# Third and fourth block sums by accumulating transfers in all pairs, and a distance table built in two halves

### What is the reference?

```python
def _swiglu(x, wg, wu, wd):                 # x 256x1024, wg and wu 1024x2816, wd 2816x1024
    return (jax.nn.silu(x @ wg) * (x @ wu)) @ wd
...
    h = _swiglu(_rmsnorm(x, g[0]), ffn_w_gate[l, 0], ffn_w_up[l, 0], ffn_w_down[l, 0])
    x = x + 0.5 * _rmsnorm(h, g[1])
...
    dist = t_loc + BLK - s_loc
    valid = (dist >= 0) & (dist < WINDOW)
    sc = sc - slopes[:, :, None, None] * dist.astype(jnp.float32)
    sc = jnp.where(mask[None, :, None, None], sc, NEG)
```

### What does the change do?

The third sum (T3, in `b_12`) and the fourth sum (T4) of every pair are made by GpSimd's accumulating DMA; before, VectorE made both of pair 0 and the fourth of pair 1. T4 is made in `b_21` in all pairs; in pairs 0 and 1 it was made in `t_2`. The loads of `b_21` for pairs 1 and 2 wait for the split of the units 15 and 27. The distance table for the attention is built in two halves of four heads, the second behind the transfers of pair 0 of FFN1.

```diff
-VECTOR_SUMS = ((0, Q_T1), (0, Q_T2), (0, Q_T3), (0, Q_T4), (1, Q_T1), (1, Q_T2), (1, Q_T4), (2, Q_T1), (2, Q_T2))
+VECTOR_SUMS = ((0, Q_T1), (0, Q_T2), (1, Q_T1), (1, Q_T2), (2, Q_T1), (2, Q_T2))
-        quad_src = {Q_B21: b_21, Q_B11: b_11, Q_T1: t_1, Q_T2: t_2, Q_T3: b_12, Q_B22: b_22}
+        quad_src = {Q_B21: b_21, Q_B11: b_11, Q_T1: t_1, Q_T2: t_2, Q_T3: b_12, Q_B22: b_22, Q_T4: b_21}
-            return quad_src[q] if q != Q_T4 else (b_21 if p == 2 else t_2)
+            return quad_src[q]
@@ def t3_count(s, p):
-            return 16 * (2 * SEVEN.index(s) + p)
+            return 16 * (3 * SEVEN.index(s) + p + 1)
@@ load_seven(s), SyncE
-                sp.wait_ge(sum_ok, sum_count(s, 0, Q_T4))
+                sp.wait_ge(raw_done, n + 16)
                 block(3, 1)
...
                 sp.wait_ge(raw_done, n + 22)
                 block(0, 2)
                 half_chunk(37, 10, 0)
-                sp.wait_ge(sum_ok, sum_count(s, 1, Q_T4))
+                sp.wait_ge(raw_done, n + 28)
                 block(3, 2)
@@ quad_hi(n), ScalarE
-                        act.wait_ge(t4_landed, 16 * (SEVEN.index(s) + 1))
+                        act.wait_ge(t4_landed, t3_count(s, p))
@@ seven(s), VectorE
-                def sum_third(p):
-                    dve.wait_ge(sum_ok, sum_count(s, p, Q_T1))
-                    dve.tensor_tensor(b_12, b_12, b_22, ALU.add).then_inc(sum_ok, 1)
-                def sum_fourth(p):
-                    dve.wait_ge(quad_landed[2], 32 * (pair_no(s, p) + 1))
-                    dve.wait_ge(raw_done, n + (12, 24)[p])
-                    dve.tensor_tensor(t_2, t_2, b_21, ALU.add).then_inc(sum_ok, 1)
...
                 sum_second(0)
-                sum_third(0)
...
                 lo(12)
-                sum_fourth(0)
...
                 lo(24)
-                sum_fourth(1)
@@ GpSimd
-            for h in range(SWA_HQ):
...
-            a.then_inc(bias_built, 1)
+            def alibi_heads(first, last):
+                for h in range(first, last):
...
+                a.then_inc(bias_built, 1)
-            def add_blocks(s):
+            def add_blocks(s, between=None):
                 n = BASE[s]
-                for p in (1, 2):
+                for p in range(3):
                     pool.wait_ge(sum_ok, sum_count(s, p, Q_T1))
                     pool.wait_ge(quad_landed[1], 32 * (pair_no(s, p) + 1))
                     pool.dma_start(b_12, b_22, accum_op=ALU.add).then_inc(t3_landed, 16)
-                pool.wait_ge(sum_ok, sum_count(s, 2, Q_T2))
-                pool.wait_ge(raw_done, n + 29)
-                pool.dma_start(b_21, t_2, accum_op=ALU.add).then_inc(t4_landed, 16)
-            add_blocks(FFN1)
+                    pool.wait_ge(sum_ok, sum_count(s, p, Q_T2))
+                    pool.wait_ge(raw_done, n + (9, 20, 29)[p])
+                    pool.dma_start(b_21, t_2, accum_op=ALU.add).then_inc(t4_landed, 16)
+                    if between and p == 0:
+                        between(SWA_HQ // 2, SWA_HQ)
+            alibi_heads(0, SWA_HQ // 2)
+            add_blocks(FFN1, alibi_heads)
```

More of the change, by code:

```diff
@@ L2768, in _ @@
             split(n + 7)
-            dve.wait_ge(bias_built, 1)
+            dve.wait_ge(bias_built, 2)
             dve.wait_ge(misc_landed, 32)
@@ L2979, in _ @@
             link(pool.tensor_copy(dist, dist_i))
-            for h in range(SWA_HQ):
[L2981 to L2989, removed]
-            a.then_inc(bias_built, 1)
-            def add_blocks(s):
+            def alibi_heads(first, last):
+                for h in range(first, last):
+                    slope = 2.0 ** (-8.0 * (h + 1) / SWA_HQ)
+                    b0, b1 = alibi[:, h, 0:P], alibi[:, h, P:3 * P]
+                    link(pool.tensor_scalar(alibi[:, h, :], dist, -slope, None, ALU.mult))
+                    link(pool.affine_select(out=b1, in_=b1, compare_op=ALU.is_ge, fill=NEG, base=P,
+                                            pattern=[[-1, 2 * P]], channel_multiplier=1))
+                    pool.affine_select(out=b0, in_=b0, compare_op=ALU.is_ge, fill=NEG, base=0,
+                                       pattern=[[-1, P]], channel_multiplier=1)
+                    a = pool.affine_select(out=b1, in_=b1, compare_op=ALU.is_ge, fill=NEG, base=-1,
+                                           pattern=[[1, 2 * P]], channel_multiplier=-1)
+                a.then_inc(bias_built, 1)
+            def add_blocks(s, between=None):
                 n = BASE[s]
-                for p in (1, 2):
+                for p in range(3):
                     pool.wait_ge(sum_ok, sum_count(s, p, Q_T1))
```

### What does the profiler show before the change?

How to read it: one execution, slowest core, us unless ns; L and a number is a source line. 1 busy time by engine, 2 the same in 40 slices (tenths; PEclk the granted TensorE clock), 3 DMA queues, 4 the chain that set the end, 5 groups by cost and what they waited for, 6 DMA issues and landing times. The chain is left out here.

```text
span 1272.3 us, 17142 instructions
## 1 busy us (share of the span) xinstructions
PE 1254.9 (99%) x6759; PEld 1032.7 (81%) x6759; DVE 971.4 (76%) x989; ACT 743.1 (58%) x922; POOL 154.3 (12%) x132
## 2 busy tenths in 40 slices
PE   8999999999999999999999999999999999999998
PEld 7887788888778888877788887888888887788886
DVE  4487786554799896766898887897976687898895
ACT  4344555444756665756755676565667655755663
POOL 3000099000393000020000000000000200000000
PEclk9999999999999999999999999999999999999999
DMA  9997386556387665572668475865763544578562
GB/s 333 361 402 251 132 281 228 186 188 215 114 291 251 204 189 189 188 206 67 221 211 266 164 214 165 308 206 181 216 200 131 168 149 133 183 247 265 199 171 78
DMA packets 154299, 265.51 MB, mean 209 GB/s; under 512 B 9528, under 2 KB 94836, under 8 KB 152692
## 3 DMA queue, kind: packets, MB, share of 16 engines
q1 hardware_dynamic: 149504, 243.28, 55.9%
q0 software_dynamic: 4352, 21.06, 6.6%
q10 hardware_dynamic: 372, 0.19, 0.1%
HBM read 248.73 MB, written 1.05 MB: 196 GB/s over the span
## 5 line engine op out<-in xcount | busy, mean ns | idle before, releaser
L2172 DVE TENSOR_TENSOR w_lo<-raw,w_hi 128x2048 fp32r<-128x2048 f32 x147 | 340.9, 2324 | 71.7 <-ACT w_hi L1560 71.4
L1560 ACT ACTIVATE w_hi<-raw 128x2048 fp32r<-128x2048 f32 x147 | 280.1, 1910 | 66.2 <-PE ps L763 30.9
L761 PE MATMUL ps<-xT_pair,w_hi 128*128 128x256 f32 x368 | 108.3, 294 | 0.2 <-DVE xT_pair L2561 0.2
L762 PE MATMUL ps<-xT_pair,w_hi 128*128 128x256 f32 x368 | 104.8, 285 | 0.0
L763 PE MATMUL ps<-xT_pair,w_lo 128*128 128x256 f32 x368 | 104.7, 284 | 0.0
L939 PE MATMUL ps<-w_hi,xT_pair 128*128 128x512 f32 x256 | 101.2, 395 | 0.0
L940 PE MATMUL ps<-w_hi,xT_pair 128*128 128x512 f32 x256 | 99.8, 390 | 0.0
L2172 DVE TENSOR_TENSOR w_lo<-arena,w_hi 128x2048 fp32r<-128x2048 f32 x36 | 82.3, 2285 | 10.5 <-ACT w_hi L1756 10.5
L2998 POOL DMA_DIRECT2D arena<-arena x8 | 7.0, 870 | 632.7 <-DVE tmp L2417 632.7
L761 PEld LDWEIGHTS ps<-xT_pair,w_hi 128*128 128x128 f32 x368 | 71.0, 193 | 13.9 <-issue 12.3
L1756 ACT ACTIVATE w_hi<-arena 128x2048 fp32r<-128x2048 f32 x36 | 68.8, 1912 | 19.7 <-PE ps L999 12.9
(11 more groups left out here) (347 smaller groups left out, 2819.4 us busy)
## 6 DMA issues: line engine op xcount, KB each, us to landing
raw<-in_ffn_w_down SPq DMA_DIRECT2D x88, 512.0 KB, 4.5
arena<-in_ffn_w_up SPq DMA_DIRECT2D x48, 512.0 KB, 5.6
raw<-in_ffn_w_in SPq DMA_DIRECT2D x44, 512.0 KB, 4.6
raw<-in_ffn_w_gate SPq DMA_DIRECT2D x40, 512.0 KB, 3.9
raw<-in_ffn_w_up SPq DMA_DIRECT2D x40, 512.0 KB, 5.0
raw<-in_conv_w_in SPq DMA_DIRECT2D x24, 512.0 KB, 9.4
arena<-in_ffn_w_gate SPq DMA_DIRECT2D x24, 512.0 KB, 4.6
rows<-in_ffn_w_gate SPq DMA_DIRECT2D x24, 512.0 KB, 6.2
```

The costliest lines, as they stand in the source:

```text
L761: pe.matmul(o, a_hi, b_lo, start=first, stop=False, skip_group_check=True)
L762: pe.matmul(o, a_hi, b_hi, start=False, stop=False, skip_group_check=True)
L1560: act.activation(w_hi[:, slot_of(n), :], raw[:, raw_slot(n), :], ACT.Copy).then_inc(hi_ready, 1)
L2172: dve.tensor_tensor(w_lo[:, slot_of(n), :], source(n), w_hi[:, slot_of(n), :].bitcast(F32), ALU.subtract).then_inc(raw_done, 1)
```

### What were the times without the change?

| | |
|---|---|
| time, median of 3 (lowest, highest) | 1273.91 us (1272.44, 1274.10) |
| profiled execution: time, span | 1274.0 us, 1272.3 us |
| PE busy | 1254.9 us, 99% of the span |
| DVE busy | 971.4 us, 76% |
| ACT busy | 743.1 us, 58% |
| POOL busy | 154.3 us, 12% |
| granted TensorE clock, mean | 0.998 |
| DMA, mean | 209 GB/s |

### Faster or slower?

The edit cost 1.7% of the run time.

The changed kernel takes 1295.07 us (median of 4, 1294.31 to 1296.06), beside 1273.22 us for the kernel before (median of 4): 1.0171 times as long, 95% interval 1.0156 to 1.0186, so it is 21.9 us longer, a rise of 1.7%. The profiled execution took 1295.33 us, its span is 1293.6 us, 21.3 us longer than that of before.

A forecast was written before the change was run, and what follows sets the result against it. TensorE, busy 99% of the span, was taken to bound the kernel. Four stages at 7.5 us make 30 us, less 1 us given back: 1302.5 us predicted, range 1295 to 1310, slower 0.94.

The forecast's parts named there:

- the twelve VectorE sums lie beside the path: In the four seven-product stages, the sums taken from VectorE, about 2.3 us each, can give back only about 1 us.
- the load starts when unit 27 is split: Between pairs 1 and 2, the b_21 load for unit 28 starts at 1202.5; before, it was issued at 1194.25.
- a relieved VectorE does not bring the split forward: Unit 27's split follows ScalarE's copy, which waits for TensorE; were it 7 us earlier, the time would be 1273.
- TensorE took unit 28 at 1203.40: Start of unit 28 in the trace of before, from which the standstill of about 7.2 us was counted.
- forecast stall of 7.2 us: TensorE stands still before unit 28 in each of four stages, until ScalarE's copy ends at 1210.6.
- the landing: Load of unit 28: second half issued about 0.5 us later, lands 5.0 to 6.8 us after that, near 1208.7.
- The low part of unit 28 ends perhaps 0.3 us late: In each of four stages, unit 28's low part also ends late, perhaps 0.3 us on top of the 7.2 us.
- the new transfers and the split table cost nothing: Accumulating transfers, 7.5 to 10 us to landing, are issued over 10 us before their copies; first table half ends near unit 8.

The follow-up runs named there:

- the late load alone: Kernel before with one wait moved: the load of b_21 for pair 2 waits until unit 27 is split; 1297.67 us, 1.0196 times before.

### Why was the prediction right in its cause and wrong in its size?

The main cause of the 21.9 us: in the changed kernel the fourth sum of pair 1 (unit 27) lies in the buffer b_21, and the very next unit, 28, is loaded into that buffer; its load can't start before unit 27 is split (its low part made, so that the buffer is free). TensorE stands still for it in each of four stages, 14.3 us in all, and then is held up by engines that no longer run ahead, 10.0 us in all; two gains of 1.5 us each, elsewhere in the trace, stand against this. With this one wait put into the kernel before and nothing else changed, the time rose to 1297.67 us; with this one sum put back on VectorE in the changed kernel, it fell to 1271.28 us.

The prediction said slower, 1302.5 us within 1295 to 1310, by this mechanism. It came out at 1295.07 us, at the lower edge. The rise was forecast at 28.6 us and measured at 21.9 us. That the time still touches the range is luck: the stall was put 3.6 us a stage too long, and what follows it 2.2 us too short. The rise is 1.7%; if a change has to reach 2% to be called slower, the outcome was "same", which the prediction gave 0.03.

**That the twelve VectorE sums lie beside the path, worth about 1 us:** right. 27.1 us of VectorE's busy time went, and one gain came of it: TensorE's wait of 1.2 us in FFN1 is gone, 1.5 us when the matmuls of the two traces are compared one by one.

**That the load starts when unit 27 is split, and that a relieved VectorE does not bring the split forward:** right. Split done at 1217.68, load issued at 1217.71; TensorE started unit 27 at 1218.62, 0.9 us later, as before (1202.46 and 1203.40).

**That TensorE took unit 28 at 1203.40 in the trace of before:** this is the step that failed. The row at 1203.40 is the start of unit 27. Both units read `xT_pair`, and the one row was taken for the other. Unit 28 started one unit later (timeline of the kernel before):

```profile
1206.12 0.39 PE L974 MATMUL ps<-w_hi,xT_pair 128*128 128x512 f32 x1
```

So 2.7 us of the forecast stall of 7.2 us never existed. A further 0.8 us was the landing: 6.2 us were assumed from the issue of the first half to the landing of the second, 5.4 us passed (1217.71 to 1223.09). 7.2 - 2.7 - 0.8 leaves 3.7 us; measured were 14.3 / 4 = 3.6 us. The assumed 6.2 us came from the landing times of the loads into this buffer in the trace of before, 5.0 to 6.8 us each, plus the 0.5 us between the two issues. By the Trainium skill, "DMA: Bandwidth & Descriptors", section "Anatomy of one DMA", a transfer takes about 2.0 us and its bytes at 436 GB/s (fitted for transfers that GpSimd issues); for the 1 MB of a block, taken as one transfer, that is an estimate of 4.4 us. The trace has 5.4, for two halves that SyncE issues.

**"The low part of unit 28 ends perhaps 0.3 us late":** this term was far too small, and its error hid much of the other: 0.3 us was put down for what the late unit costs beyond the stall. Measured, each stage lost another 10.0 / 4 = 2.5 us behind the stall. VectorE has to make the low part of unit 28 (2.3 us), then one sum and two products for the hidden values of pair 1 (2.06 us), then the low part of 29 (2.3 us), turned values and the low part of 30; before, all this was done ahead of TensorE. The cost hardly depends on how long the stall was: in the kernel before, with that load issued once unit 26 is split, the stall was 1.35 us in a stage in the mean and the loss behind it 9.4 us in all. With VectorE's three operations on the hidden values, and ScalarE's one, placed ahead of unit 28 the time fell by 5.6 us (in a kernel whose stalls were filled with 14 products each) or 3.6 us (not filled). In the filled pair of kernels 1.4 us a stage went from behind the stall, so this much of the 2.5 us is shown to be these operations' place in the queue. Of the rest 0.15 us a stage is the clock's (below), 0.5 us goes by the waits in the trace with the late low parts of units 28 and 30, and what is left, under 0.5 us, is open.

**The clock, of which the prediction said nothing:** it did fall, to 1.2 GHz, behind the stalls, 17 us in all in the trace, and TensorE's busy time rose by 6.7 us. Yet it was hardly a term of the sum. With 14 products filling each stall the clock stayed at 2.4 GHz and the time was 1296.17 us, not less; behind the stalls 0.6 us was gained in all, in FFN3, where the clock had been down for 6.8 us. Where it was down for 3.4 us, the slow products only took the place of waits for VectorE. The Trainium skill, "TensorE: Matmul & The Clock Gate", section "HAM oscillation", warns that waits for loads can make the products behind them start cold, and counts this as lost time. The trace agrees on the first (granted clock 0.67 from 452 to 456); on the second it shows that busy time gained so is not always time lost.

**That the new transfers and the split table cost nothing:** borne out. Nothing waited for the fourth sums' transfers (10.1 us to landing in the median), and with 8 of the 12 new ones and the split table left in, and only the fourth sum of pair 1 put back, the time was 1271.28 us.

The sum, per stage: forecast 7.2 + 0.3 = 7.5 us, measured 3.6 + 2.5 = 6.1 us.

### What carries over to other kernels?

When a result is made in place, ask what is loaded into that buffer next, and how far ahead of its use. Here the same edit was free between pairs 0 and 1, where three units lie between, and cost 24 us over four stages between pairs 1 and 2, where none does. Name the consumer's row by counting units from a row that only one of them can be, not by its operand's name. And price a stall of the leading engine with two terms: its length, and the time that the helpers need to get ahead again; work of theirs that could run in the stall should not stand behind the late unit.

### What did the runs show of the hardware?

The granted clock did not fall behind every stall of the same length: with the late load alone FFN1 stood still nearly as long as in the changed kernel (unit 27 to 28: 6.08 us, beside 6.30) and ran on at 1.00, while the other three stages fell to half. The length alone does not decide: with the hidden values of pair 1 made ahead of unit 28 TensorE stood still for 3.1 us in FFN1 and the clock fell, and for 3.4 us in FFN2 and it did not. The stalls of 0.9 to 2.3 us brought no fall. Where the clock was down for 3.4 us, it cost 0.7 us when no wait for VectorE stood in the same place (8.66 us for the same work, beside 7.93), and nothing when one did (9.33 us in both cases). Where it was down for 6.8 us, it cost 0.5 to 0.6 us even then (9.85 to 9.95 us, beside 9.33).
